# Two transformer stacks on one core: 48 expert slots, adaLN chunks moved, squares summed on GpSimd, two norms without a wait between them

**Profiler page.** One profiled execution on the slowest core, in us unless ns is written; L12 is line 12 of the kernel. 1 busy time (PEld: TensorE's weight loads), 2 busy tenths in 40 slices (PEclk: granted clock), 3 DMA queues, 4 the chain that ended last, 5 costly groups with the idle time before them and its releaser, 6 DMA issues. The chain is left out here.

```text
span 1745.4 us, 18889 instructions
## 1 busy us (share of the span) xinstructions
PE 1653.6 (95%) x7420; PEld 1132.2 (65%) x7420; DVE 758.8 (43%) x1458; ACT 428.6 (25%) x690; POOL 20.4 (1%) x23
## 2 busy tenths in 40 slices
PE   3999899999989998999999899999998999899997
PEld 3767743333367676333334688788886778788886
DVE  7766533233147674332331366576632541333301
ACT  4234211111042332111110462322202223322211
POOL 0100000000001000000000000000000000000000
PEclk9999899999999998999999999999999999999999
DMA  9647469999951673799999238577673223233340
GB/s 407 251 187 322 190 250 409 420 422 420 422 196 64 243 311 145 309 407 420 422 420 424 109 142 341 235 296 311 266 308 145 97 97 145 97 145 145 105 160 24
DMA packets 54527, 446.30 MB, mean 256 GB/s; under 512 B 6304, under 2 KB 6304, under 8 KB 6944
## 3 DMA queue, kind: packets, MB, share of 16 engines
q1 hardware_dynamic: 54432, 445.00, 63.3%
HBM read 443.93 MB, written 1.05 MB: 255 GB/s over the span
## 5 line engine op out<-in xcount | busy, mean ns | idle before, releaser
L442 PE MATMUL bank<-normed,weight_ring 128*128 128x256 f32 x1728 | 380.7, 384 | 18.4 <-ACT normed L1856 18.4
L442 PEld LDWEIGHTS bank<-normed,weight_ring 128*128 128x128 f32 x1728 | 332.5, 193 | 66.5 <-DVE normed L1208 20.3
L1245 DVE SCALAR_TENSOR_TENSOR weight_ring<-weight_ring,parameter_table 128x1024 f32<-128x1024 f32 x192 | 237.1, 1279 | 26.7 <-DMA weight_ring<-weights 26.7
L812 PE MATMUL bank<-weight_ring,arena 128*64 128x512 f32 x1024 | 244.3, 601 | 1.7 <-DVE arena L1216 1.7
L1216 DVE COPY arena<-bank 128x512 f32<-128x512 f32 (+3 forms) x136 | 78.8, 580 | 328.9 <-PE bank L735 102.2
L1856 ACT ACTIVATE arena<-bank,parameter_table 128x256 f32<-128x256 f32 (+1 forms) x182 | 101.5, 557 | 414.7 <-PE bank L442 211.3
L1208 DVE SCALAR_TENSOR_TENSOR arena<-bank,parameter_table,arena 128x255 f32<-128x255 f32 (+2 forms) x236 | 113.7, 482 | 185.5 <-ACT arena L1856 179.0
L1860 ACT ACTIVATE arena<-bank 128x512 f32<-128x512 f32 x120 | 71.6, 597 | 435.0 <-PE bank L735 136.1
L514 PE MATMUL bank<-normed,weight_ring 128*128 128x256 f32 (+1 forms) x672 | 154.2, 384 | 0.0
L1165 PE MATMUL bank<-arena,weight_ring 128*128 128x256 f32 x704 | 154.2, 379 | 0.0
L812 PEld LDWEIGHTS bank<-weight_ring,arena 128*64 128x64 f32 x1024 | 65.7, 136 | 128.6 <-issue 128.5
(11 more groups left out here) (156 smaller groups left out, 1381.4 us busy)
## 6 DMA issues: line engine op xcount, KB each, us to landing
weight_ring<-weights SPq DMA_DIRECT2D x310, 1024.0 KB, 10.0
weight_ring<-weights SPq DMA_DIRECT2D x43, 2048.0 KB, 9.2
weight_ring<-weights SPq DMA_DIRECT2D x16, 1408.0 KB, 6.2
parameter_table<-table SPq DMA_DIRECT2D x1, 3679.0 KB, 33.5
residual<-x_t SPq DMA_DIRECT2D x1, 1024.0 KB, 14.1
y_t<-residual SPq DMA_DIRECT2D x4, 256.0 KB, 2.1
parameter_table<-table SPq DMA_DIRECT2D x1, 727.5 KB, 4.1
weight_ring<-weights SPq DMA_DIRECT2D x2, 32.0 KB, 25.5
```

The lines of the kernel that those rows point to most:

```text
L442: ins = pe.matmul(bank[0:width, (m - m0) * T:(m - m0 + 1) * T], w[:, k, m * P:m * P + width], rhs[:, k, :], start=start, stop=(k == nk - 1 ...
L812: ins = pe.matmul(bank[64 * j:64 * j + 64, :], mo.gath[:, half, k, rows:rows + 64], wv[:, 2 * kk + j, :], start=(k == 0), stop=(k == KT - 1))
L1245: vec.scalar_tensor_tensor(out=w, in0=w, scalar=col("one"), in1=row, op0=ALU.mult, op1=ALU.mult, accum_out=mods[:, 4 * j + m:4 * j + m + 1 ...
```

**Timings so far.**

- time, median of 3 runs: 1751.95 us (1750.42 to 1753.09)
- profiled execution, its own time: 1747.18 us
- its span: 1745.4 us
- PE busy: 1653.6 us (95%)
- PEld busy: 1132.2 us (65%)
- DVE busy: 758.8 us (43%)
- ACT busy: 428.6 us (25%)
- POOL busy: 20.4 us (1%)
- mean transfer rate: 256 GB/s

**Computes.**

```python
def rmsnorm(x, g):
    return x * lax.rsqrt(jnp.mean(x * x, axis=-1, keepdims=True) + EPS) * g

# first stack, both layers
mod = c_act @ w_ada[layer] + b_ada[layer]
sh_mix, sc_mix, g_mix, sh_ffn, sc_ffn, g_ffn = jnp.split(mod[:, None, :], 6, axis=-1)
h = rmsnorm(x, norm_mix_g[layer]) * (1.0 + sc_mix) + sh_mix
x = x + g_mix * token_mixer(h, ...)
h = rmsnorm(x, norm_ffn_g[layer]) * (1.0 + sc_ffn) + sh_ffn
x = x + g_ffn * hierarchical_moe(h, ...)   # 4 groups of 8 experts, top 2 of the best group
...
x = rmsnorm(x, final_norm_g)
# second stack, i = 0 (RG-LRU) and 1 (GLA)
h = rmsnorm_2(x, norm_g[i, 0]) * (1.0 + sc_m) + sh_m
x = x + gt_m * rmsnorm_2(mixer(h), norm_g[i, 1])
h = rmsnorm_2(x, norm_g[i, 2]) * (1.0 + sc_f) + sh_f
x = x + gt_f * rmsnorm_2(conv_ffn(h, ...), norm_g[i, 3])
```

**Patch.**

- An expert has 48 slots. The picked tokens of an expert lie 48 columns apart; the stationary operand of an expert product is still 64 columns wide and so takes the next expert's first 16 along. The gather matmuls stream 192 columns for 256, and the copies of their output are as much narrower. The columns behind the last expert are set to zero once.
- In each layer of the first stack two adaLN chunks of the next layer move from the expert stage's weights and VectorE program to the end of the mixer's; the others are loaded a place earlier.
- Behind both mixers, the recurrence, the attention and both feed-forwards GpSimd adds the squares of tiles 2 to 5 to those of tiles 0 and 1, and TensorE sums four tiles at the end, in place of eight that lay between its output matmuls.
- The second stack's first norm is computed from the same squares as the final norm of the first: the squares are weighted by the squared gain, with epsilon folded in, its `Ln` takes epsilon squared for its bias, and the gains are multiplied. The final norm's own factor is applied to the residual behind the modulated norm.

```diff
@@ -37,7 +37,9 @@
 BIG = 1e30
 GROUP_SLOTS = 128
 N_SLOTS = N_GROUPS * GROUP_SLOTS
-EXPERT_SLOTS = 64
+EXPERT_SLOTS, EXPERT_STEP = 48, 64
+HALF_SLOTS = 4 * EXPERT_SLOTS
+GATHERED = HALF_SLOTS + EXPERT_STEP - EXPERT_SLOTS
 N_PAIRS = N_EXPERTS // 2
 PAIRS = PER_GROUP // 2
 PE_ARM, V_ARM, S_ARM = 200, 160, 120
...
@@ -153,14 +158,15 @@
                 main += [("gate_up", l, p, c) for c in range(4)]
             if p > 0:
                 main += [("down", l, 2 * p - 2), ("down", l, 2 * p - 1)]
-        beside = {("in", l, "bc"): 4, ("in", l, "tok"): 5, ("in", l, "rg"): 6, ("in", l, "z1"): 7, ("out", l, 1): 8,
-                  ("gate_up", l, 0, 0): 9, ("gate_up", l, 0, 1): 10, ("gate_up", l, 0, 2): 11}
+        beside = {("in", l, "bc"): 4, ("in", l, "tok"): 5, ("in", l, "hg"): 6, ("in", l, "z0"): 7, ("out", l, 0): 8,
+                  ("out", l, 1): 9, ("gate_up", l, 0, 0): 10, ("gate_up", l, 0, 1): 11, ("gate_up", l, 0, 2): 12,
+                  ("gate_up", l, 1, 0): 13}
         for key in main:
             if key in beside:
-                out.append(("ada", l, beside[key]))
-            elif key in [("gate_up", l, max(p, 1), 1) for p in MOE_ADA]:
-                i = MOE_ADA.index(key[2] if key[2] > 1 else 0)
-                out.append(("ada", 1, i) if l == 0 else ("ada_2", 0, i))
+                i = beside[key]
+                out.append(("ada", l, i) if i < 12 else after(l, i - 12))
+            elif key in [("gate_up", l, p, 1) for p in MOE_ADA]:
+                out.append(after(l, 2 + MOE_ADA.index(key[2])))
             out.append(key)
     out += [("rg_in", 0, 2), ("rg_in", 0, 3), ("rg_gates", 0, 0), ("ada_2", 0, 4), ("rg_in", 0, 0), ("rg_in", 0, 1)]
     out += [("ada_2", 0, i) for i in (5, 6)] + [("rg_out", 0, 0), ("rg_out", 0, 1)] + [("ada_2", 0, i) for i in (7, 8, 9)]
...
@@ -455,6 +463,15 @@
                     pe.wait_ge(*at("sq", n, k))
                     pe.matmul(bank[:, 0:T], mean_all, squares[:, k, :], start=(k == 0),
                               stop=(k == KT - 1)).then_inc(*PE.tick(("ms", n, k)))
+
+            def gathered_square(n, bank):
+
+                pe.wait_ge(*at("sq_sum", n))
+                for k in (0, 1, 6, 7):
+                    if k > 1:
+                        pe.wait_ge(*at("sq", n, k))
+                    ins = pe.matmul(bank[:, 0:T], mean_all, squares[:, k, :], start=(k == 0), stop=(k == KT - 1))
+                ins.then_inc(*PE.tick(("ms", n, KT - 1)))
             def settle_stage(stage):
...
@@ -705,9 +722,7 @@
                 pe.wait_ge(*at("ssd_normed", l))
                 for g in range(4):
                     out_bank(g, range(4))
-                    if g:
-                        mean_square(norm, (2 * g - 2, 2 * g - 1), banks[4])
-                mean_square(norm, (6, 7), banks[4])
+                gathered_square(norm, banks[4])
                 PE.mark(("end", "p", "mix", l))
             def gathered_experts(l):
...
@@ -732,8 +747,8 @@
                     pe.wait_ge(*at("h_group", l, g, i // 2))
                     for j in range(2):
                         k = 2 * i + j
-                        ins = pe.matmul(bank[:, j * T:(j + 1) * T], mo.h_group[:, k * P:(k + 1) * P],
-                                        mo.pick2[:, half * T:(half + 1) * T], start=True, stop=True)
+                        ins = pe.matmul(bank[:, j * T:j * T + HALF_SLOTS], mo.h_group[:, k * P:(k + 1) * P],
+                                        mo.pick2[:, half * HALF_SLOTS:(half + 1) * HALF_SLOTS], start=True, stop=True)
                     ins.then_inc(*PE.tick(("gather", l, g, half, i)))
                 def turn_weights(g):
...
@@ -808,8 +823,8 @@
                     for kk in range(2):
                         k = 2 * c + kk
                         for j in range(2):
-                            rows = q * P + 64 * j
-                            ins = pe.matmul(bank[64 * j:64 * j + 64, :], mo.gath[:, half, k, rows:rows + 64],
+                            rows = (2 * q + j) * EXPERT_SLOTS
+                            ins = pe.matmul(bank[64 * j:64 * j + 64, :], mo.gath[:, half, k, rows:rows + EXPERT_STEP],
                                             wv[:, 2 * kk + j, :], start=(k == 0), stop=(k == KT - 1))
                     ins.then_inc(*GATE_UP.tick(("used", *key), *[("gate_up", l, p)] * (c == 3)))
...
@@ -977,12 +992,24 @@
                 n0, up, down = PE.n, GATE_UP.n, DOWN.n
                 norm = NORM_OF["moe", l] + 1
+                def twice_normed():
+
+
+                    pe.wait_ge(*at("final_weights"))
+                    for k in range(KT):
+                        pe.wait_ge(*at("sq", norm, k))
+                        ins = pe.matmul(banks[3][:, 0:T], final[:, k:k + 1].broadcast_to([P, P]), squares[:, k, :],
+                                        start=(k == 0), stop=(k == KT - 1))
+                    ins.then_inc(*PE.tick(("ms", norm + 1, KT - 1)))
+
                 def arm_ends():
                     pe.sem_inc(PE.sem, n0 + top - PE.n)
                     PE.n = n0 + top
                     PE.mark(("experts", l))
-                    mean_square(norm, range(KT), banks[2])
+                    if l == DEPTH - 1:
+                        twice_normed()
+                    mean_square(norm, range(KT), banks[5 if l == DEPTH - 1 else 2])
                 with pe.If(flag < 1):
                     gathered_experts(l)
...
@@ -1014,10 +1041,7 @@
                                     ins = pe.matmul(banks[0][:, m * T:(m + 1) * T], w[:, k, m * P:(m + 1) * P], src[:, k, :],
                                                     start=(k == 0 and m == 0), stop=(k == KT - 1), skip_group_check=True)
                             ins.then_inc(*PE.tick(("proj", stage, 0)))
-                        if c or half:
-                            g = 2 * c + half - 1
-                            mean_square(norm, (2 * g, 2 * g + 1), banks[4])
-                mean_square(norm, (6, 7), banks[4])
+                gathered_square(norm, banks[4])
             def rglru():
                 settle_stage(("rg", 0))
...
@@ -1165,9 +1189,7 @@
                         ins = pe.matmul(bank[:, 0:T], w[:, k, :], ff.act[:, k, :], start=(k == 0), stop=(k == FT - 1))
                     ins.then_inc(*PE.tick(("ffn_down", l, m), ("used", *key)))
                     u += 1
-                    if m:
-                        mean_square(n + 1, (m - 1,), banks[4])
-                mean_square(n + 1, (KT - 1,), banks[4])
+                gathered_square(n + 1, banks[4])
                 if l + 1 < DEPTH:
                     mean_square(n + 2, range(KT), banks[7])
                 PE.mark(("end", "p", "ffn", l))
...
@@ -1336,6 +1357,12 @@
                 def chunk(i, parts=range(4)):
                     ada(12 * l + i, parts)
+                later = iter([(i, parts) for i in range(6, 14) for parts in ((0, 1), (2, 3))])
+
+                def more(n=1):
+                    for _ in range(n):
+                        chunk(*next(later))
+
                 def taps(u):
                     m = CONV_AT[u]
                     conv_taps(pairs(mix_bank(u)), [mix.conv[:, m + j, :] for j in range(2)],
...
@@ -1471,12 +1499,12 @@
                 vec.wait_ge(*at("in_free", l, "z1"))
                 tt(mix.o[:, 2:4, :], mix.o[:, 2:4, :], mix.silu_z[:, 2:4, :], ALU.mult)
                 tt(mix.sq[:, 2:4, :], mix.o[:, 2:4, :], mix.o[:, 2:4, :], ALU.mult, ("ssd_sq", l))
-                chunk(10, (2, 3))
+                more(2)
                 vec.wait_ge(*at("ssd_rstd", l))
                 for m in range(4):
                     stt(mix.o[:, m, :], mix.o[:, m, :], col("ssd_norm_g", 4 * l + m), mix.sq[:, m // 2, :], ALU.mult, ALU.mult,
                         *[("ssd_normed", l)] * (m == 3))
-                chunk(11)
+                more(2)
                 m_ = mod(l)
                 norm = NORM_OF["mix", l] + 1
                 vec.wait_ge(*at("ada", 12 * l + 5))
...
@@ -1486,18 +1514,22 @@
                         m = 2 * g + j
                         stt(x[:, m, :], mix_out(m), m_[:, 16 + m:17 + m], x[:, m, :], ALU.mult, ALU.add,
                             *[("x", norm, g)] * j)
+                    if g in (1, 2):
+                        more()
                 V.mark(("end", "v", "mix", l))
             def gathered_experts(l):
                 misc = banks[7]
                 slots = col("slot_no", 0, N_SLOTS)
+                numbers = slots.rearrange("p (e n) -> p e n", n=EXPERT_STEP)[:, :, 0:EXPERT_SLOTS]
+                picked = mo.pick2.rearrange("p (e n) -> p e n", n=EXPERT_SLOTS)
                 def sent(g, bank):
                     vec.wait_ge(*at("sent", l, g))
                     copy(mo.sent, bank[:, 0:4], ("sent_copy", l, g))
-                    ts(mo.pick2, slots, mo.sent[:, 0:1], None, ALU.is_equal, None)
-                    stt(mo.pick2, slots, mo.sent[:, 1:2], mo.pick2, ALU.is_equal, ALU.add, ("pick2", l, g))
```

(81 more changed lines are left out.)

**Estimate beforehand.** The prediction took TensorE and DMA as both full in the expert stage, and TensorE as the chain behind the other stages. Expert stage 15 + matmuls 15 + norms 7 - VectorE work 4 = 33 us off, to 1719 us, range 1705 to 1735.

**After the run.** Faster: a run takes 1.6% less time than it did.

With the change the kernel takes 1725.13 us (median of 4 runs, 1724.15 to 1726.76) against 1752.52 us before (4 runs), 27.4 us less: a ratio of 0.9842 with a 95% interval of 0.9824 to 0.9860. The profiled execution took 1724.15 us, its span is 1722.1 us, and the span of before was 1745.4 us, 23.3 us more.

What follows compares the result with a forecast made beforehand.

Steps and rivals of the forecast that it cites:

- expert stages: First stack's expert stage: DMA and TensorE both full, both cut; the smaller saving counts, 7.5 us per layer, 15 in all.
- the ends of the stages: Behind mixers, recurrence, attention and feed-forwards: 38 interleaved sum matmuls of 0.44 us leave TensorE, 17 us, counted as 15.
- norms between the stacks: Between the stacks: second norm no longer waits for the first, 8 us; final norm's matmuls overrun a gap; counted 7.
- matmuls out of TensorE's order, second stack (26 of 38): Recurrence and attention: six interleaved matmuls leave each; feed-forwards: seven each; at 0.44 us, 10 of the 15 us.
- mixers: 5 of those 15 off, 4 given back: Behind each mixer six 0.44 us matmuls go, GpSimd's last sum hides; 4 us given back for more VectorE work.
- The strongest way to slower: Expert stage: an expert gets 49 to 64 tokens, the dense arm runs, time near 2155 us; chance of slower 0.05.

**Why the prediction was right, and which of its terms were off.**

The change was forecast to take 33 us off, to 1719 us with a range of 1705 to 1735; the kernel took 1725.13 us, 27.4 us less. It named three places: the expert stages, where TensorE and the weight transfers are both full; the ends of the stages, where 38 matmuls of a norm's sum leave TensorE's order; and the two norms between the stacks. The direction, the three places and the mechanism of the largest term held. Three sizes were off, all to the same side, and the largest miss is the expert stage; no miss made up for another, and the range held because it went up to 1735 us. The two traces differ by 23.3 us, as the profiled execution of before was 5 us quicker than its median. By these traces, in us:

| term | forecast | traces |
|---|---|---|
| expert stages | 15 off | 10.0 off |
| matmuls out of TensorE's order, second stack (26 of 38) | 10 of 15 off | 8.7 off |
| norms between the stacks | 7 off | 7.2 off |
| mixers: 5 of those 15 off, 4 given back | 1 off | 2.4 on |
| routing and the norm ahead of mixer 1 | 0 | 0.2 on |

**The main cause: the expert stage, 10 us, much of it only with both cuts.** The forecast said that TensorE and the transfers are both full there, so that a gain needs less of both, and took the smaller of the two savings. The runs bear out the first half. The stage, mean of both layers, takes 267.1 us before and 262.2 us with the change. With 64 slots alone put back it takes 265.7 us, with the adaLN chunks alone put back 266.6 us, and with both put back and the rest of the change kept 268.3 us. Counted from the kernel before, moving the chunks alone gains 1.5 us per layer, the narrower gathers alone 0.6 us, and both 5.0 us; counted from the kernel with both put back it is 2.7, 1.8 and 6.2 us. Either way the two together gain more than their sum, by 2.9 or by 1.7 us. These are single traces: eight stages with both cuts, in four kernels, take 261.1 to 262.8 us, but with the chunks put back the two layers take 267.5 and 265.6 us, so the 0.6 us by itself is not clear of the variation.

**The term that was mis-sized: 7.5 us per layer, measured 5.0.** The forecast put the gathers at a quarter of the 67.2 us that they keep TensorE busy, 8.4 us per layer, and took a little off. They fell by 13.6 us in both layers, 6.8 per layer, of which 0.9 lies ahead of the stage. Of a matmul's 67.2 / 128 = 0.525 us 0.11 went, a quarter of the 0.43 us that such a matmul costs in a long run: the first block of eight went from 3.62 to 2.76 us, and what a short block takes beyond 0.43 us per matmul did not shrink. And the limit changes within the stage, which a minimum over the whole stage doesn't show. The experts run in sixteen pairs; the down-projections of the thirteenth to fifteenth pair in layer 0 on TensorE's timeline (start us, us, what, idle time ahead in brackets), before and after:

```profile
442.50 3.60 PE L835 MATMUL bank<-weight_ring,arena 128*64 128x512 f32 x16
...
455.38 3.60 PE L835 MATMUL bank<-weight_ring,arena 128*64 128x512 f32 x16
...
469.40 3.65 PE L835 MATMUL bank<-weight_ring,arena 128*64 128x512 f32 x16 [0.96 <-issue]
```

```profile
438.59 3.60 PE L850 MATMUL bank<-weight_ring,arena 128*64 128x512 f32 x16
...
451.47 3.60 PE L850 MATMUL bank<-weight_ring,arena 128*64 128x512 f32 x16
...
465.70 3.65 PE L850 MATMUL bank<-weight_ring,arena 128*64 128x512 f32 x16 [1.17 <-DVE arena L1218]
```

In both kernels the first step takes 12.88 us, without idle time: TensorE's own pace. The second takes 14.02 us before and 14.23 after, with 0.96 and 1.17 us of idle time ahead. TensorE sets the pace as long as the ring has weights ahead; at the end the transfers do, at 6.29 MB per pair and 421 GB/s, 14.9 us, which is what each of these steps takes with the chunks alone put back (14.90 us); with 64 slots alone put back each takes 12.88 us. At the thirteenth pair the change was 6.1 us ahead of the kernel before (207.9 us from the stage's start for 214.0), which is the gathers' 6.8 us per layer less the 0.9 us of the four gather blocks that lie ahead of the stage. At the fifteenth it was 5.9 us ahead in layer 0 and 4.1 in layer 1 (235.0 and 235.8 for 240.9 and 239.9): in layer 1 that step grew from 13.0 to 14.7 us and took 1.7 us of the lead. A faster TensorE reaches the transfers' limit sooner.

**The step that failed: the mixers.** The forecast counted six matmuls of 0.44 us off behind each mixer, said that GpSimd's sum hides, and gave back 4 us for more VectorE work in general. An adaLN product is one VectorE operation of 128 x 1024, and two pieces of two products each now lie between the last residual updates, whose squares the norm sums. The matmuls did go, but only four of the six had been on the path: the pair behind the last bank (196.02 before) ran while VectorE and ScalarE made the last squares, and TensorE waited 0.99 us after it. Four give 1.7 us: the last output matmul of mixer 0 ends at 194.9 us for 196.2, after output matmuls that began 0.4 us later. But the route (the routing matmuls behind the mixer's norm) starts at 202.93 us for 201.47. Each timeline has start us, us, engine, line and operation, and idle time ahead in brackets: TensorE before, then TensorE, VectorE and GpSimd with the change:

```profile
192.57 3.62 PE L687 MATMUL bank<-arena,weight_ring 128*128 128x256 f32 x16
196.02 1.03 PE L456 MATMUL bank<-squares,parameter_table 128*128 128x256 f32 x4
198.04 1.13 PE L456 MATMUL bank<-squares,parameter_table 128*128 128x256 f32 x4 [0.99 <-ACT squares L1856]
201.47 6.73 PE L957 MATMUL bank<-parameter_table,normed 128*128 128x36 f32 x32 [2.31 <-ACT normed L1856]
```

```profile
174.00 20.88 PE L704 MATMUL bank<-arena,weight_ring 128*128 128x256 f32 x96
195.71 1.13 PE L473 MATMUL bank<-squares,parameter_table 128*128 128x256 f32 x4 [0.83 <-POOL squares L2329]
198.68 1.94 PE L473 MATMUL bank<-squares,parameter_table 128*128 128x256 f32 x4 [1.83 <-ACT squares L1892]
202.93 7.01 PE L972 MATMUL bank<-parameter_table,normed 128*128 128x36 f32 x32 [2.31 <-ACT normed L1892]
```

```profile
188.94 1.27 DVE L1266 SCALAR_TENSOR_TENSOR weight_ring<-weight_ring,parameter_table 128x1024 f32<-128x1024 f32 x1
...
190.14 2.28 DVE L1266 SCALAR_TENSOR_TENSOR weight_ring<-weight_ring,parameter_table 128x1024 f32<-128x1024 f32 x1
...
192.35 0.99 DVE L1229 SCALAR_TENSOR_TENSOR residual<-bank,modulations,residual 128x256 f32<-128x256 f32 x2
...
194.46 2.28 DVE L1266 SCALAR_TENSOR_TENSOR weight_ring<-weight_ring,parameter_table 128x1024 f32<-128x1024 f32 x1
...
196.87 1.00 DVE L1229 SCALAR_TENSOR_TENSOR residual<-bank,modulations,residual 128x256 f32<-128x256 f32 x2
```

```profile
189.86 1.48 POOL L2329 TENSOR_TENSOR squares<-squares 128x512 f32<-128x512 f32 x1 [94.75 <-ACT squares L1892]
194.18 1.48 POOL L2329 TENSOR_TENSOR squares<-squares 128x512 f32<-128x512 f32 x1 [2.84 <-ACT squares L1892]
```

The second adaLN product of each piece takes 2.28 us instead of 1.28, both times while GpSimd's addition runs (189.86 to 191.34, 194.18 to 195.66). So the last residual update starts at 196.87 us, 2 us after its bank was full; in the kernel before it started at the bank's end. The squares, the last two matmuls and the norm follow it. Of the four matmuls of the sum the first two wait 0.83 us for GpSimd and the last two 1.83 us for ScalarE's squares. Those last two then take 1.94 us where before two took 1.13: the engine had been idle twice in a row, and the granted clock of the stretch is lower, between its levels of 1.2 and 2.4 GHz (in the 3 us from 198 us on it was 1.00 before and 0.64 with the change):

```profile
195.00:215.00 20.00, 14.14 (x69) 12.74 (x67) 10.46 (x42) 10.03 (x18) 0.00 (x0) 0.74 0.46 191
```

```profile
195.00:215.00 20.00, 13.17 (x56) 11.60 (x56) 11.41 (x39) 8.51 (x17) 0.66 (x1) 0.66 0.27 106
```

0.74 before, 0.66 after. From the last output matmul to the route it takes 5.3 us before and 8.0 and 7.9 us after: some 2.7 us lost per layer, more than the 1.7 us that the four matmuls had given. Two other kernels with this end of the mixer take 7.2 to 7.8 us, so some 2 us are lost at the least. Three runs show that it is the adaLN pieces and GpSimd together. With the adaLN chunks back in the expert stage it takes 5.3 us though GpSimd still adds. With GpSimd's additions gone it takes 5.3 us though the pieces stay (every product at 1.28 us). With both pieces moved ahead of the additions it takes 5.7 and 6.5 us; there TensorE waits 1.44 us for GpSimd's sums, which end at 197.45 us, 1.4 us behind the last output matmul, instead of hiding. Of the eight products that each mixer gained, the other four lie earlier and cost nothing that shows: mixer 1 reaches its output matmuls 134.0 us after its start in both kernels.

The Trainium skill, "SBUF — State Buffer", section "SBUF: two separate sides", says that VectorE with two SBUF inputs and GpSimd share a port pair under an exclusive lock, which the one that starts first holds for its whole instruction. The trace agrees: the adaLN product reads a weight chunk and a row of the parameter table, both in SBUF, and it grows by 1.00 us, about what was left of the GpSimd addition (1.20 us, 190.14 to 191.34); the addition itself takes 1.48 us there, and 1.27 with no adaLN piece beside it.

**The step that held best: the norms between the stacks.** The second norm was to wait no longer for the first: forecast 8 us of the chain less some 1 us of TensorE, 7 in all. The stretch from the last scatter matmul to the second stack's first projection went from 16.73 to 9.55 us, and with the two norms put back alone it is 17.08 us and the kernel takes 1735.85 us.

**The second stack: counted too high.** Twenty-six of the 38 matmuls lie there; at 0.44 us they would be 11.4 us, and 10 of the 15 us fell to them. But behind recurrence and attention two of six, and behind each feed-forward one of seven, had been in the shadow of the last square, as in the mixers. Twenty were on the path, 20 x 0.43 = 8.7 us, and the traces show 8.7 us over the four stretches. That the two agree so closely is luck: the stretches, from 0.3 to 3.8 us, vary by some 2 us of their own, and from the start of its down-projections to the end of the sum a feed-forward gained 2.1 us and not 2.6. More traces give the same size: from the second stack's first projection to the end of the span it takes 749.4 to 755.8 us in the six kernels with the shorter sums, 751.8 on the mean, and 759.0 and 761.7 us in the two with the sums as before. With all sums put back alone the kernel takes 1733.26 us, 8 us more, and 10 by the ratios, which leave some 5 us either way.

The strongest way to slower, an expert with more than 48 tokens and so the arm that runs all experts over all tokens, did not come: the two layers ran their 512 narrow gate/up products (1024 records) as before. No run took that arm. Its price had been counted as 676 us of matmuls against 240 us of transfers; against the 262 us that the stage takes it would be 22 us lower.

**What to carry to other kernels.**

Where two limits are both full, undo each cut by itself: here cuts worth 0.6 to 1.8 and 1.5 to 2.7 us per layer alone were worth 5.0 to 6.2 together. Undo both at once too, since the kernel so made need not give back the time of before (268.3 us per stage for 267.1). And follow the pace through the stage, since a ring that starts full lets one engine set it first and the transfers later. Before matmuls are taken out ahead of a norm, look at what its last operand waits for: here VectorE work put between the residual updates, made longer by a GpSimd helper, cost more than the matmuls gave.

**What the runs showed of the hardware.**

- A VectorE product of 128 x 1024 with both inputs in SBUF took 2.28 us instead of 1.28 beside a GpSimd addition of 128 x 512, and the addition 1.48 instead of 1.27. With GpSimd's additions left out the same product at the same place took 1.28 us.
- Transfers of 1024 KB, with some of 2048 KB between them, held 420 to 422 GB/s into one core for over 150 us. The Trainium skill, "SBUF — State Buffer", section "A bandwidth-pool intuition that's wrong (but worth ruling out)", lists some 436 GB/s for the sixteen DMA engines, which the trace nearly reaches, and some 358 GB/s between HBM and a core, worked out there as half of a stack's 716 GB/s. The trace exceeds the latter, with one core at work: here the measurement decides.
- A float32 matmul of 192 columns took 0.42 us and one of 256 columns 0.525 us in the same place (gather groups, 53.6 and 67.2 us for 128 matmuls, in blocks of two to eight): a quarter fewer columns saved a fifth of the time there.
- The same sixteen projection matmuls, right behind the idle time of a norm, took 7.15 us with the adaLN chunks put back, 8.83 us in the kernel before and 10.12 us with 64 slots put back. The granted clock in the 10 us from 505 us on was 1.00, 0.83 and 0.66 of 2.4 GHz. Differences of 1 to 3 us between single stretches of two kernels can be this.
